# The gelu-times-value product of a GeGLU block, moved from VectorE to GpSimd

**Trace summary.** How to read it: one execution, slowest core, us unless ns; L and a number is a source line. 1 busy time by engine, 2 the same in 40 slices (tenths; PEclk the granted TensorE clock), 3 DMA queues, 4 the chain that set the end, 5 groups by cost and what they waited for, 6 DMA issues and landing times.

```text
span 2085.6 us, 37265 instructions; the slowest of 8 cores (2047.5 to 2085.6 us)
## 1 busy us (share of the span) xinstructions
PE 1901.8 (91%) x11191; PEld 1014.7 (49%) x11364; DVE 1468.8 (70%) x2265; ACT 1124.6 (54%) x1910; POOL 534.0 (26%) x1285
## 2 busy tenths in 40 slices
...
GB/s 265 174 130 180 230 110 120 146 129 126 147 132 122 128 131 138 126 137 92 83 232 169 136 142 1 101 42 51 91 17 125 1 111 31 76 67 26 116 1 61
DMA packets 246292, 231.73 MB, mean 111 GB/s; under 512 B 201792, under 2 KB 202048, under 8 KB 245568
## 3 DMA queue, kind: packets, MB, share of 16 engines
...
...
## 4 chain that ended last, share of the span: by engine, by line
PE 71%; DMA 8%; issue 7%; DVE 6%; ACT 4%; POOL 2%; SPq 1%; DVEq 0%; ACTq 0%; POOLq 0%
PE ps L836 29%; PE ps L798 12%; PE ps L847 11%; PE ps L691 9%; PE ps L720 6%; DMA tT_sb<-hc_sb 2%; DMA xn_sb<-x2d 2%; DMA tT_sb<-mix_sb 1%; DMA fr_sb<-wfold 1%; DMA X_sb<-xall 1%; ACT L859 1%; DVE kt_sb L1188 1%; POOL sm_sb L1386 1%; DVE cb_sb L1348 1%; ACT P_sb L1011 1%
## 5 line engine op out<-in xcount | busy, mean ns | idle before, releaser
L836 PE MATMUL ps<-h2T_sb,upw_sb 128*128 128x512 bf16 x2755 | 613.6, 382 | 10.4 <-DVE h2T_sb L1325 3.3
L836 PEld LDWEIGHTS ps<-h2T_sb,upw_sb 128*128 128x128 bf16 x2816 | 276.2, 98 | 341.7 <-issue 24.2
L847 PE MATMUL ps<-dnw_sb,aT_sb 128*128 128x512 bf16 x1381 | 318.4, 391 | 19.7 <-DVE aT_sb L1366 18.0
L1383 POOL TENSOR_SCALAR sm_sb<-sm_sb 128x1 f32<-128x1 f32 x230 | 74.1, 322 | 869.1 <-ACT junk_sb L1085 263.7
L1065 ACT ACTIVATE cb_sb<-ps,vecs_sb 128x512 f32<-128x512 f32 x352 | 254.7, 774 | 30.7 <-PE ps L836 29.4
L1338 DVE SCALAR_TENSOR_TENSOR cb_sb<-ps,vecs_sb,cb_sb 128x511 f32<-128x511 f32 x352 | 247.3, 744 | 33.0 <-ACT cb_sb L1065 15.3
L1348 DVE SCALAR_TENSOR_TENSOR cb_sb<-ps,vecs_sb,cb_sb 128x510 f32<-128x510 f32 x352 | 245.9, 739 | 0.0
L847 PEld LDWEIGHTS ps<-dnw_sb,aT_sb 128*128 128x128 bf16 x1408 | 140.1, 100 | 196.7 <-issue 53.0
L1386 POOL TENSOR_TENSOR sm_sb<-sm_sb 128x1 f32<-128x1 f32 x230 | 143.0, 622 | 33.9 <-POOL sm_sb L1383 7.6
L798 PE MATMUL ps<-wV_sb,tT_sb 128*128 128x512 bf16 x507 | 128.0, 409 | 17.7 <-DMA tT_sb<-hc_sb 11.8
L1366 DVE TENSOR_TENSOR aT_sb<-cb_sb 128x512 bf16<-128x512 f32 x176 | 120.0, 682 | 27.8 <-ACT cb_sb L1078 27.8
...
## 6 DMA issues: line engine op xcount, KB each, us to landing
...
```

What stands on the lines that cost most here:

```text
L836: ins = mm(u[:, 512 * v:512 * v + 512], upw[:, j, v * 1024 + k * 128:v * 1024 + (k + 1) * 128], h2T[:, k, :], start=k == 0, stop=k == 7)
L847: ins = mm(u[:, n * 512:(n + 1) * 512], aT[:, j, i * 128:(i + 1) * 128], dnw[:, j, n * 512:(n + 1) * 512], start=j == 0, stop=j == NJ - 1)
```

**Starting point.**

| | before |
|---|---|
| time, two runs | 2090.26 and 2310.55 us (median 2200.4 us) |
| the profiled execution | 2087.15 us |
| span of its slowest core, core 4 | 2085.6 us |
| spans of the 8 cores | 2047.5 to 2085.6 us |
| PE busy | 1901.8 us (91%) |
| DVE busy | 1468.8 us (70%) |
| ACT busy | 1124.6 us (54%) |
| POOL busy | 534.0 us (26%) |

**Computes.**

```python
def conv_ffn(h, w_up, conv_w, conv_b, w_down):
    u = h @ w_up                                  # 1024 -> 2 x 2816
    C = u.shape[-1]
    u = lax.conv_general_dilated(
        u, conv_w.reshape(CONV_WIDTH, 1, C).astype(u.dtype), window_strides=(1,),
        padding=[(CONV_WIDTH - 1, 0)], dimension_numbers=('NWC', 'WIO', 'NWC'),
        feature_group_count=C) + conv_b
    gate, val = jnp.split(u, 2, axis=-1)
    return (jax.nn.gelu(gate, approximate=True) * val) @ w_down
```

**Patch.**

`mu` goes from VectorE's list to GpSimd's, with the same waits and the same operands (two f32 halves of 128x512 in, one bf16 tile out). In the first group it stands in GpSimd's table just ahead of the small halo products `hl1`, `hl2`, `hl3` of the next group's same tile; in the other groups its place is 0.5 later than it was, after the tile's `hl` steps and before those of the next tile.

```diff
@@ the table of the first group, VectorE (cut) @@
-t0.0.17 mu.0.16 t1.0.18 ... t0.0.21 mu.0.21
+t0.0.17 t1.0.18 ... t0.0.21
@@ the table of the first group, GpSimd (cut) @@
+mu.0.0 hl1.1.0 hl2.1.0 hl3.1.0 mu.0.1 hl1.1.1 hl2.1.1 hl3.1.1 hl1.0.10
...
+mu.0.4 hl1.1.4 hl2.1.4 hl3.1.4 fend.0 hl1.0.12 hl2.0.12 hl3.0.12 mu.0.5
@@ the other groups @@
             add(tj + 5.5, "dve", "t0", g, j)
             add(tj + 8.6, "act", "gl", g, j)
-            add(tj + 8.7, "dve", "mu", g, j)
+            add(tj + 9.2, "pool", "mu", g, j)
             if g + 1 < NG:
                 add(tj + 6.0, "pool", "hl1", g + 1, j)
@@ the instruction @@
-            elif kind == "mu":
...
-                dve.wait_ge(*at("gl", s, j))
...
-                ins = dve.tensor_tensor(aT[:, j, :], cb[n % 3][:, 0, :], cb[n % 3][:, 1, :], ALU.mult)
...
+            elif kind == "mu":
...
+                pool.wait_ge(*at("gl", s, j))
...
+                ins = pool.tensor_tensor(aT[:, j, :], cb[n % 3][:, 0, :], cb[n % 3][:, 1, :], ALU.mult)
```

More of the change, by code:

```diff
@@ L164 @@
     "dve": """
[L165 to L194, removed]
@@ L195 @@
-n0h.57 pm1.47 padd1.47 fg.26 mxx.48 crc.48 cp.48 pm0.49 ors.25 padd0.49 scan.26 rec.25 n1h.49 pm1.48 sub.26
+cdve.0 cdve.1 cdve.2 cdve.3 n0h.0 sc.0 n0h.1 sc.1 sc.2 sc.3 n0h.2 sc.4 n0h.3 sc.5 sc.6 sc.7 n0h.4 n0h.5 fg.0 fg.1
+scan.0 scan.1 kt.0 n0h.6 n0h.7 kt.1 mh.0 mh.1 fg.2 fg.3 n0h.8 n0h.9 scan.2 mme.0 kt.2 scan.3 n0h.10 n0h.11 kt.3
+n0h.12 fg.4 n0h.13 fg.5 scan.4 scan.5 kt.4 n0h.14 n0h.15 kt.5 n0h.16 fg.6 n0h.17 fg.7 scan.6 fwke.0 scan.7 kt.6
+n0h.18 n0h.19 kt.7 fwke.1 fwke.2 n0h.20 fg.8 n0h.21 fg.9 scan.8 fwke.3 scan.9 kt.8 n0h.22 n0h.23 kt.9 fwke.4 fwke.5
@@ new lines @@
+n0h.24 fg.10 fg.11 n0h.25 scan.10 fwke.6 kt.10 scan.11 n0h.26 n0h.27 fwke.7 kt.11 fg.12 sc.8 sc.9 sc.10 sc.11 n0h.28
+sc.12 n0h.29 sc.13 fg.13 sc.14 sc.15 scan.12 scan.13 kt.12 n0h.30 n0h.31 kt.13 fg.14 scan.14 sc.16 sc.17 sc.18 kt.14
+sc.19 n0h.32 qs.15 sc.20 fg.15 sc.21 sc.22 sinit.0 n0h.33 gs.15 scan.15 sc.23 sub.15 n0h.34 sc.24 kt.15 z.30 sc.25
+qt.15 sc.26 am.15 n0h.35 sc.27 qs.16 sc.28 tn.30 fg.16 z.31 n0h.36 tn.31 sc.29 sc.30 ors.15 sc.31 n0h.37 rec.15
+den.31 scan.16 rcp.31 gs.16 on.31 sub.16 den.32 n0h.38 rcp.32 on.32 n0h.39 kt.16 z.32 qt.16 qs.17 am.16 tn.32 pm0.31
@@ new lines @@
+z.33 padd0.31 fg.17 tn.33 n1h.31 ors.16 rec.16 scan.17 mxx.31 sub.17 den.33 gs.17 rcp.33 on.33 crc.31 cp.31 kt.17
+z.34 n0h.40 qt.17 pm0.32 padd0.32 qs.18 tn.34 am.17 z.35 pm1.31 n1h.32 padd1.31 den.34 tn.35 rcp.34 fg.18 on.34
+n0h.41 pm0.33 mxx.32 padd0.33 ors.17 crc.32 cp.32 rec.17 n1h.33 gs.18 scan.18 sub.18 pm1.32 mxx.33 padd1.32 kt.18
+z.36 crc.33 cp.33 den.35 rcp.35 pm0.34 on.35 padd0.34 qt.18 qs.19 n1h.34 fg.19 tn.36 am.18 z.37 n0h.42 pm1.33 mxx.34
+padd1.33 tn.37 n0h.43 crc.34 cp.34 den.36 rcp.36 on.36 pm0.35 ors.18 padd0.35 scan.19 n1h.35 rec.18 pm1.34 sub.19
@@ new lines @@
+padd1.34 kt.19 gs.19 z.38 qt.19 mxx.35 n0h.44 tn.38 am.19 crc.35 den.37 cp.35 pm0.36 rcp.37 padd0.36 on.37 z.39
+n0h.45 tn.39 n1h.36 den.38 rcp.38 on.38 qs.20 fg.20 pm1.35 mxx.36 padd1.35 crc.36 cp.36 pm0.37 ors.19 padd0.37
+scan.20 n1h.37 rec.19 pm1.36 sub.20 padd1.36 kt.20 gs.20 z.40 qt.20 mxx.37 crc.37 cp.37 tn.40 den.39 pm0.38 rcp.39
+padd0.38 on.39 z.41 am.20 tn.41 n1h.38 n0h.46 n0h.47 pm1.37 padd1.37 qs.21 pm0.39 mxx.38 padd0.39 ors.20 den.40
+rcp.40 on.40 crc.38 cp.38 rec.20 n1h.39 fg.21 gs.21 scan.21 pm1.38 mxx.39 padd1.38 sub.21 crc.39 cp.39 pm0.40 kt.21
@@ new lines @@
+padd0.40 z.42 qt.21 n1h.40 qs.22 den.41 rcp.41 on.41 n0h.48 pm1.39 padd1.39 mxx.40 tn.42 am.21 z.43 n0h.49 crc.40
+tn.43 cp.40 pm0.41 padd0.41 fg.22 den.42 rcp.42 on.42 n1h.41 ors.21 scan.22 rec.21 pm1.40 mxx.41 padd1.40 sub.22
+gs.22 crc.41 kt.22 cp.41 z.44 pm0.42 qt.22 padd0.42 tn.44 z.45 tn.45 n1h.42 am.22 den.43 rcp.43 on.43 pm1.41
+padd1.41 n0h.50 n0h.51 qs.23 mxx.42 crc.42 cp.42 den.44 rcp.44 on.44 pm0.43 ors.22 padd0.43 fg.23 rec.22 n1h.43
+scan.23 pm1.42 sub.23 padd1.42 kt.23 z.46 gs.23 pm0.44 mxx.43 padd0.44 qt.23 tn.46 crc.43 z.47 cp.43 n1h.44 am.23
@@ new lines @@
+den.45 tn.47 rcp.45 on.45 n0h.52 n0h.53 qs.24 pm1.43 mxx.44 padd1.43 den.46 rcp.46 on.46 crc.44 cp.44 fg.24 pm0.45
+ors.23 padd0.45 rec.23 pm1.44 n1h.45 padd1.44 scan.24 gs.24 sub.24 kt.24 z.48 pm0.46 mxx.45 padd0.46 den.47 qt.24
+rcp.47 on.47 crc.45 cp.45 tn.48 n1h.46 z.49 am.24 qs.25 tn.49 n0h.54 n0h.55 pm1.45 mxx.46 padd1.45 den.48 rcp.48
+on.48 crc.46 cp.46 fg.25 pm0.47 ors.24 padd0.47 rec.24 n1h.47 scan.25 pm1.46 gs.25 padd1.46 sub.25 kt.25 mxx.47 z.50
+qt.25 crc.47 cp.47 tn.50 am.25 pm0.48 den.49 padd0.48 rcp.49 z.51 on.49 tn.51 n1h.48 n0h.56 qs.26 den.50 rcp.50
@@ L196 @@
+on.50 n0h.57 pm1.47 padd1.47 fg.26 mxx.48 crc.48 cp.48 pm0.49 ors.25 padd0.49 scan.26 rec.25 n1h.49 pm1.48 sub.26
 padd1.48 kt.26 z.52 gs.26 qt.26 pm0.50 mxx.49 padd0.50 tn.52 am.26 crc.49 z.53 cp.49 n1h.50 den.51 tn.53 rcp.51
 on.51 qs.27 fg.27 n0h.58 n0h.59 pm1.49 mxx.50 padd1.49 crc.50 cp.50 den.52 rcp.52 on.52 pm0.51 ors.26 padd0.51
-scan.27 n1h.51 rec.26 pm1.50 sub.27 padd1.50 kt.27 gs.27 z.54 qt.27 mxx.51 crc.51 cp.51 tn.54 den.53 pm0.52
-rcp.53 padd0.52 on.53 z.55 am.27 tn.55 n1h.52 n0h.60 n0h.61 pm1.51 padd1.51 qs.28 pm0.53 mxx.52 padd0.53 ors.27
@@ L200 @@
[L200 to L214, removed]
@@ L215 @@
-t1.0.17 mu.0.16 t0.0.17 t1.0.18 mu.0.17 t0.0.18 t1.0.19 mu.0.18 t0.0.19 t1.0.20 mu.0.19 t0.0.20 t1.0.21 mu.0.20
-t0.0.21 mu.0.21
+scan.27 n1h.51 rec.26 pm1.50 sub.27 padd1.50 kt.27 gs.27 z.54 qt.27 mxx.51 crc.51 cp.51 tn.54 den.53 pm0.52 rcp.53
+padd0.52 on.53 z.55 am.27 tn.55 n1h.52 n0h.60 n0h.61 pm1.51 padd1.51 qs.28 pm0.53 mxx.52 padd0.53 ors.27 den.54
+rcp.54 on.54 crc.52 cp.52 rec.27 n1h.53 fg.28 gs.28 scan.28 pm1.52 mxx.53 padd1.52 sub.28 crc.53 cp.53 pm0.54 kt.28
+padd0.54 z.56 qt.28 n1h.54 qs.29 den.55 rcp.55 on.55 n0h.62 pm1.53 padd1.53 mxx.54 tn.56 am.28 z.57 n0h.63 crc.54
@@ new lines @@
+tn.57 cp.54 pm0.55 padd0.55 fg.29 n1h.55 ors.28 den.56 rcp.56 on.56 rec.28 pm1.54 mxx.55 padd1.54 scan.29 crc.55
+gs.29 cp.55 sub.29 pm0.56 padd0.56 kt.29 n1h.56 z.58 qt.29 den.57 rcp.57 on.57 pm1.55 tn.58 padd1.55 z.59 mxx.56
+tn.59 am.29 crc.56 cp.56 pm0.57 padd0.57 den.58 rcp.58 qs.30 on.58 n1h.57 ors.29 fg.30 rec.29 pm1.56 gs.30 padd1.56
+mxx.57 scan.30 sub.30 crc.57 cp.57 kt.30 pm0.58 z.60 padd0.58 qt.30 n1h.58 tn.60 am.30 pm1.57 den.59 padd1.57 rcp.59
+z.61 on.59 tn.61 mxx.58 crc.58 cp.58 qs.31 pm0.59 ors.30 padd0.59 den.60 rcp.60 on.60 rec.30 pm1.58 n1h.59 padd1.58
@@ new lines @@
+fg.31 gs.31 scan.31 pm0.60 mxx.59 padd0.60 sub.31 crc.59 cp.59 n1h.60 kt.31 z.62 qt.31 den.61 rcp.61 on.61 pm1.59
+padd1.59 mxx.60 tn.62 am.31 z.63 tn.63 crc.60 cp.60 pm0.61 padd0.61 ors.31 den.62 rcp.62 on.62 n1h.61 rec.31 pm1.60
+den.63 padd1.60 rcp.63 n2h.-1 mxx.61 on.63 n2h.0 n2e.-1 crc.61 n2e.0 cp.61 pm0.62 n2h.1 padd0.62 n2e.1 n2h.2 n1h.62
+n2e.2 n2h.3 pm1.61 padd1.61 mxx.62 n2e.3 crc.62 cp.62 pm0.63 padd0.63 t1.0.0 n1h.63 t0.0.0 t1.0.1 t0.0.1 pm1.62
+padd1.62 mxx.63 t1.0.2 t0.0.2 crc.63 cp.63 t1.0.3 t0.0.3 t1.0.4 t0.0.4 pm1.63 padd1.63 t1.0.5 t0.0.5 t1.0.6 t0.0.6
@@ L217 @@
+t1.0.7 t0.0.7 t1.0.8 t0.0.8 t1.0.9 t0.0.9 t1.0.10 t0.0.10 t1.0.11 t0.0.11 t1.0.12 t0.0.12 t1.0.13 t0.0.13 t1.0.14
+t0.0.14 t1.0.15 t0.0.15 t1.0.16 t0.0.16 t1.0.17 t0.0.17 t1.0.18 t0.0.18 t1.0.19 t0.0.19 t1.0.20 t0.0.20 t1.0.21
+t0.0.21
 """,
@@ L222 @@
 n0a.18 n0b.18 n0a.19 pcar.8 n0b.19 n0a.20 n0b.20 n0a.21 n0b.21 pcar.9 n0a.22 n0b.22 n0a.23 pcar.10 n0b.23 n0a.24
[L223 to L231, removed]
@@ L232 @@
-n0b.47 wc.9 pm.40.0 n1a.38 n1b.38 pa1.37 pb1.37 pm.40.1 pa0.39 pb0.39 wc.10 ra.20 rb.20 n1a.39 n1b.39 pa1.38
-pb1.38 cr.21 wc.11 wa.21 pa0.40 pb0.40 pm.41.0 pm.41.1 n1a.40 n1b.40 n0a.48 n0b.48 pa1.39 pb1.39 wc.12 n0a.49
-n0b.49 pa0.41 pb0.41 pm.42.0 pm.42.1 n1a.41 n1b.41 wc.13 ra.21 rb.21 pa1.40 pb1.40 cr.22 wa.22 pa0.42 pb0.42
-wc.14 pm.43.0 pm.43.1 n1a.42 n1b.42 pa1.41 pb1.41 pm.44.0 pm.44.1 n0a.50 n0b.50 n0a.51 n0b.51 wc.15 pa0.43
-pb0.43 ra.22 rb.22 n1a.43 n1b.43 pa1.42 pb1.42 wc.16 cr.23 wa.23 pa0.44 pb0.44 pm.45.0 pm.45.1 n1a.44 n1b.44
@@ L237 @@
-wc.17 pm.46.0 pm.46.1 n0a.52 n0b.52 n0a.53 n0b.53 pa1.43 pb1.43 wc.18 pa0.45 pb0.45 ra.23 pa1.44 rb.23 pb1.44
-n1a.45 n1b.45 pm.47.0 pm.47.1 wc.19 cr.24 wa.24 pa0.46 pb0.46 n1a.46 n1b.46 pm.48.0 wc.20 n0a.54 n0b.54 pm.48.1
-n0a.55 n0b.55 pa1.45 pb1.45 pa0.47 pb0.47 wc.21 ra.24 rb.24 n1a.47 n1b.47 pa1.46 pb1.46 pm.49.0 pm.49.1 cr.25
-wa.25 wc.22 pa0.48 pb0.48 pm.50.0 pm.50.1 n1a.48 n1b.48 n0a.56 n0b.56 n0a.57 n0b.57 wc.23 pa1.47 pb1.47 pa0.49
-pb0.49 ra.25 rb.25 wc.24 n1a.49 n1b.49 cr.26 pa1.48 pb1.48 pm.51.0 pm.51.1 wa.26 pa0.50 pb0.50 wc.25 n1a.50
@@ L242 @@
-n1b.50 pm.52.0 pm.52.1 n0a.58 n0b.58 n0a.59 n0b.59 pa1.49 pb1.49 wc.26 pa0.51 pb0.51 ra.26 rb.26 n1a.51 n1b.51
-cr.27 pa1.50 pb1.50 wc.27 pm.53.0 pm.53.1 wa.27 pa0.52 pb0.52 n0a.60 n0b.60 n0a.61 n0b.61 wc.28 pm.54.0 n1a.52
-n1b.52 pa1.51 pb1.51 pm.54.1 pa0.53 pb0.53 wc.29 ra.27 rb.27 n1a.53 n1b.53 pa1.52 pb1.52 cr.28 wc.30 wa.28
```

(7 more changed lines are left out.)

74 lines of the change are left out of this document (51 added, 23 removed).

**After the run.** The kernel needs nearly the same time, 0.35% more.

| | before | after |
|---|---|---|
| median of all timed runs | 2084.09 us (42 runs) | 2088.77 us (43 runs) |
| ratio after / before, 95% interval | | 1.0035, 1.0019 to 1.0051 |
| the profiled execution, span of its slowest core | 2085.6 us (core 4) | 2088.5 us (core 5) |
| DVE busy | 1468.8 us | 1447.9 us |
| POOL busy | 534.0 us | 743.5 us |

A forecast was written before the change was run, and what follows sets the result against it. The prediction took TensorE to bound the feed-forward part, with the gain only in the eight turns from up to down. From 2090 us, 8 us of turns and some 5 us of clock off made 2077 us, range 2058 to 2096.

The forecast's parts named there:

- TensorE sets the pace; VectorE's 120 us are nearly all off the path: Feed-forward tiles: TensorE needs 3.56 us a tile, VectorE about 3.5; taking 0.68 us off VectorE speeds no tile.
- On GpSimd I estimate 1.2 to 1.5 us: Each product on GpSimd, two f32 inputs: 1.2 to 1.5 us, fitting in a tile's time; one-input select takes 0.92 us.
- The eight turns get 1.0 us shorter each, 8 us, and some 5 us of clock come back: Up-to-down turn of each group: 1.0 of 2.25 us saved, 8 us, plus some 5 us of matmuls at lower clock.
- GpSimd and VectorE hinder each other in SBUF: All 176 tiles: each product holds VectorE 1.3 us, tile about 4.1 us, adding some 95 us; slower by over 2%: 0.08.

**Why the prediction was wrong.**

The forecast was 2077 us against 2090 us, 0.6% faster; the kernel became 0.35% slower (ratio 1.0035, 1.0019 to 1.0051). That 2088.8 us lies inside the range of 2058 to 2096 us says little for the reasoning: the range was wide against the gain, and the 2090 us that it started from was one high run, where the median of 42 is 2084.1 us.

**The main cause.** At the turn from the first group to the second, the move to GpSimd started a chain of four norm blocks late. The first scaling came 11.0 us after the start of the down-projection instead of 8.4 us; TensorE's next up-projection waited 5.7 us instead of 2.5 us for the last block and then ran its first matmuls at half clock. That turn grew from 117.2 us to 122.1 us, 4.9 of the some 7 us lost. The start is late for two reasons. The product, and the halo steps queued with it, stand ahead of the norm steps that GpSimd also makes, which costs 1.4 us. And the norm's sum of squares on ScalarE starts 1.2 us late, since VectorE delivers the last taps later.

With the first norm block put ahead of the last gelu and the last product, and every product left on GpSimd, the turn took 116.3 us, so the late start is shown as the cause of that turn's loss. With only the last two products of the first group moved, it took 121.0 us; with only those two back on VectorE, it took 119.8 us. So the order of GpSimd's list makes about half of it or more, and the other products the rest. The timed runs cannot check this split: with those two back, the ratio to the kernel before was 1.0048 (1.0023 to 1.0073). Outside that turn, the first group is some 0.7 us longer and the last down-projection 0.3 us, in all six profiles with most of the products on GpSimd, and neither was tried alone. The six later stretches cost between nothing and 4 us: 712.7 to 714.7 us in four profiles with the products on GpSimd, 709.6 and 714.1 us in two with them on VectorE.

**"TensorE sets the pace; VectorE's 120 us are nearly all off the path": right for the pace of the tiles.** Relieving VectorE sped no tile up: 22 tiles took 76.2 to 76.6 us in groups 3 to 8 of both kernels. That is 3.5 us a tile; the forecast's 3.56 us came from dividing by 2755 matmuls, where 8 groups of 22 tiles of 16 make 2816. But the 120 us were not relief: VectorE's busy time fell by 20.9 us only, and its share of the chain of work that ended last rose from 6% to 23%.

**"On GpSimd I estimate 1.2 to 1.5 us": right.** It took 1.27 us, and 1.26 to 1.29 us in every one of 176 on all cores. The Trainium skill (GPSIMD Engine Reference, Elementwise — side-by-side cycle accounting) has about 2.6 cycles an element at 1.2 GHz for two inputs; an estimate from it is 512 x 2.6 / 1.2 = 1.11 us, a little under the trace's 1.27 us.

**"The eight turns get 1.0 us shorter each, 8 us, and some 5 us of clock come back": wrong, and the step that failed.** TensorE's waits for products in the down-projections went from 17.5 us to 16.7 us as a mean of the cores, and to 19.4 us in a second profile, where 8 us less were forecast; the six later stretches took 714.7 us against 714.1 us, so no clock came back either. Nor were there eight such waits: they lay in six turns of about 3 us, and in none of the first and the last group. The mechanism was half right. VectorE did finish the last tile's taps meanwhile. But ScalarE's list still put a norm block's sum of squares, held some 4 us by a load, ahead of the last two gelus, and GpSimd's list put halo and norm steps between the last two products, which started 2.77 us apart in the turn looked at. There TensorE waited 0.75 + 2.18 us where it had waited about 3 us in one piece. Two runs show both limits. With the last product put right behind the one before it, the six later stretches took 696.2 us instead of 714.7 us and the ratio to the kernel before was 0.9969 (0.9946 to 0.9993). With that norm block, its steps on GpSimd and VectorE included, behind the last gelu and product, they took 687.4 us and the ratio was 0.9891 (0.9843 to 0.9938). The gain that was forecast was there to be had, but the order of the lists held it.

**What was not seen at all.** There are seven turns with a next group, and in the first of them the product is not the last thing that TensorE waits for: the norm is. The forecast treated all turns as one, and looked at the product's cost on GpSimd but not at what stands behind it in GpSimd's list: it put the 4.9 us of that turn at nothing.

**"GpSimd and VectorE hinder each other in SBUF": the way to the other side, right in kind, wrong in place and size.** The forecast had each product hold VectorE up for its whole length, 95 us in all. The tap passes, which read one operand from PSUM, did not slow down (739 ns against 744). The four-column halo add with two SBUF inputs did, from 157 to 562 ns, and on core 7 it ended when the product did (started at 1197.26 us for 0.92 us, the product at 1196.88 us for 1.28 us). That is (562 - 157) x 176 = 71 us of VectorE, nearly all off the path. In the later turns it does not set the time: the add took 640 ns in the kernel with the norm block behind the last product, which was the fastest. In the first turn it probably counts: with the last two products back on VectorE and 174 on GpSimd, the turn was 119.8 us, still 2.6 us over the kernel before, and the last taps came late. No run took the slow add away alone, so its share is argued from the timeline. The Trainium skill (GPSIMD Engine Reference, Specifications) says that GpSimd shares its SBUF interfaces with VectorE and contends with instructions of two SBUF inputs or in a 2-port mode; the trace agrees for two SBUF inputs: the halo add has them and slows, the tap passes have one and do not.
